# Plain gated layers: a fourth group of seven down products in place of three direct units of early rows

**Profile.** How to read it: one execution, slowest core, us unless ns; L and a number is a source line. 1 busy time by engine, 2 the same in 40 slices (tenths; PEclk the granted TensorE clock), 3 DMA queues, 4 the chain that set the end, 5 groups by cost and what they waited for, 6 DMA issues and landing times.

```text
span 2736.6 us, 46133 instructions
## 1 busy us (share of the span) xinstructions
PE 2727.2 (100%) x18546; PEld 2488.6 (91%) x18546; DVE 2058.6 (75%) x2754; ACT 1623.5 (59%) x2519; POOL 142.1 (5%) x160
## 2 busy tenths in 40 slices
PE   9999999999999999999999999999999999999999
PEld 8999987599999999999976799999987889999998
DVE  7778766767687787787757587787876746989968
ACT  6556644665566685565626565566754546666665
POOL 0000000000000000000000000000001100000000
PEclk9999999999999999999999999999999999999999
DMA  7776614037776327775331247765233323777651
GB/s 220 180 196 174 178 55 101 17 101 185 190 211 162 103 84 206 178 213 158 93 92 49 93 131 178 207 164 169 78 97 92 93 77 101 181 194 203 153 179 55
DMA packets 177139, 382.55 MB, mean 140 GB/s; under 512 B 35616, under 2 KB 80032, under 8 KB 176928
## 3 DMA queue, kind: packets, MB, share of 16 engines
q1 hardware_dynamic: 159216, 315.63, 37.1%
q0 software_dynamic: 17568, 63.97, 13.7%
q10 hardware_dynamic: 144, 0.00, 0.0%
HBM read 364.87 MB, written 12.58 MB: 138 GB/s over the span
## 4 chain that ended last, share of the span: by engine, by line
PE 99%; DVE 0%; DMA 0%; issue 0%; ACT 0%; SPq 0%; DVEq 0%
PE banks L742 31%; PE banks L743 31%; PE banks L744 31%; PE banks L1292 1%; PE banks L1314 1%; PE banks L1351 1%; PE banks L1303 1%; PE banks L1355 0%; PE banks L1341 0%; PE banks L781 0%; PE banks L1445 0%; DVE PT L3179 0%; PE banks L1274 0%; PE banks L1238 0%; DMA X<-in_x 0%
## 5 line engine op out<-in xcount | busy, mean ns | idle before, releaser
L742 PE MATMUL banks<-HH,WH 128*128 128x256 f32 (+1 forms) x3244 | 1015.8, 313 | 0.6 <-DVE HL L2284 0.4
L743 PE MATMUL banks<-HH,WL 128*128 128x256 f32 (+1 forms) x3244 | 1010.9, 312 | 0.0
L744 PE MATMUL banks<-HL,WH 128*128 128x256 f32 (+1 forms) x3244 | 1010.7, 312 | 0.0
L742 PEld LDWEIGHTS banks<-HH,WH 128*128 128x128 f32 x3244 | 619.1, 191 | 43.6 <-issue 8.3
L743 PEld LDWEIGHTS banks<-HH,WL 128*128 128x128 f32 x3244 | 619.2, 191 | 34.7 <-issue 1.0
L744 PEld LDWEIGHTS banks<-HL,WH 128*128 128x128 f32 x3244 | 619.1, 191 | 34.1
L588 DVE TENSOR_TENSOR WL<-raw,WH 128x1024 fp32r<-128x1024 f32 (+1 forms) x308 | 370.5, 1205 | 215.6 <-ACT WH L583 214.4
L583 ACT ACTIVATE WH<-raw 128x1024 fp32r<-128x1024 f32 (+1 forms) x308 | 319.3, 1040 | 291.7 <-DVE raw L2527 121.9
L742 PE MATMUL banks<-SH,WH 128*128 128x256 f32 x1472 | 416.7, 283 | 0.8 <-issue 0.8
L743 PE MATMUL banks<-SH,WL 128*128 128x256 f32 x1472 | 416.6, 283 | 0.0
L744 PE MATMUL banks<-SL,WH 128*128 128x256 f32 x1472 | 416.6, 283 | 0.0
(11 more groups left out here) (341 smaller groups left out, 3666.8 us busy)
## 6 DMA issues: line engine op xcount, KB each, us to landing
extra_raw<-in_w_quarters SPq DMA_DIRECT2D x96, 512.0 KB, 4.3
raw<-in_w_quarters SPq DMA_DIRECT2D x48, 512.0 KB, 4.8
raw<-in_w_in SPq DMA_DIRECT2D x46, 512.0 KB, 3.7
spare_raw<-in_w_quarters SPq DMA_DIRECT2D x36, 512.0 KB, 4.1
extra_raw<-in_w_quarters POOLq DMA_DIRECT2D x36, 512.0 KB, 7.4
raw<-in_w_down SPq DMA_DIRECT2D x30, 512.0 KB, 3.7
extra_raw<-in_last_quarters SPq DMA_DIRECT2D x26, 512.0 KB, 4.3
raw<-in_w_quarters POOLq DMA_DIRECT2D x24, 512.0 KB, 6.0
```

The costliest lines, as they stand in the source:

```text
L742: e.matmul(o, wh, ah, start=start, stop=False, skip_group_check=skip)
L743: e.matmul(o, wl, ah, start=False, stop=False, skip_group_check=skip)
L744: return e.matmul(o, wh, al, start=False, stop=stop, skip_group_check=skip)
```

**Starting point.**

| | before |
|---|---|
| time, median of 3 | 2737.84 us |
| profiled execution: its own time | 2738.5 us |
| profiled execution: span | 2736.6 us |
| TensorE busy | 2727.2 us (100%) |
| VectorE busy | 2058.6 us (75%) |
| ScalarE busy | 1623.5 us (59%) |
| share of TensorE in the chain that ended last | 99% |
| granted TensorE clock of the core | 1.00 |
| DMA, mean over the span | 140 GB/s |

**Computes.**

```python
def swiglu(x, w_gate, w_up, w_down):
    return (jax.nn.silu(x @ w_gate) * (x @ w_up)) @ w_down   # 1024 -> 2816 -> 1024

for i in range(DEPTH):                                        # DEPTH = 2
    h = rmsnorm(x, g_ffn1_pre[i])
    x = x + 0.5 * rmsnorm(swiglu(h, w1_gate[i], w1_up[i], w1_down[i]), g_ffn1_post[i])
    x = x + mixer(x)
    h = rmsnorm(x, g_ffn2_pre[i])
    x = x + 0.5 * rmsnorm(swiglu(h, w2_gate[i], w2_up[i], w2_down[i]), g_ffn2_post[i])
    x = x + embedding_layer(x)
# a block of the second kind follows; its gated layer has a convolution and width 3072
```

**Modification.** In the plain gated layers (`four_down`) one early unit is left, rows 8 and 9 of one half; rows 10 to 15 of that half go into a fourth group of seven products after the third, with three row pairs in place of four (`first = 1`). The orders of ScalarE and VectorE around it are rewritten (`*_short_rows`, `*_of_four`), the four quarters of the fourth group are added to its half's banks, as those of the first group are, and the seeds of the other half's banks are spread over the fourth group. The layer of the second block keeps its three groups. The core of the diff; the rest passes on the order of units, the slots of the parked sums and the places of results:

```diff
@@ -109,14 +109,26 @@
     return (FF2 if s > 8 else FF) // 256
 
 
+def four_down(s):
+    return s < 9
+
+
+def early_units(s):
+    return 1 if four_down(s) else 4
+
+
 def seven_groups(s):
-    return range(2, gated_groups(s) + 3)
+    return range(2, gated_groups(s) + 3 + four_down(s))
+
+
+def down_groups(s):
+    return range(gated_groups(s), gated_groups(s) + 3 + four_down(s))
 
 
 def down_half(s, g):
 
     n = gated_groups(s)
-    return n % 2 if g == n else 1 - n % 2
+    return n % 2 if g in (n, n + 3) else 1 - n % 2
 
 
 class Weights:
...
                          self.rows(up, l, kp * 256, 2, g * 256 + shift, 256))
-        for kp in range(4):
+        for kp in range(early_units(s)):
             self.add((s, "early", kp),
                      self.rows(down, l, (DOWN_SEVEN + 2 * kp) * P, 2, down_half(s, gated_groups(s)) * 512, 512))
-        for g in seven_groups(s)[-3:]:
+        for g in down_groups(s):
             for ph in range(PHASES):
                 self.add((s, "seven", g, ph))
         for k in range(DOWN_WHOLE, width // P):
...
 
-            return two((R, RP)[t]) if g == gated_groups(s) + 2 else quadrant(t, m)
+            n = gated_groups(s)
+            if g < n + 2:
+                return quadrant(t, m)
+            return two((R, RP)[t]) if m else C[:, t, 0, :].rearrange("p (c t) -> p c t", c=2)
 
         def quarter_out(s, g, t, m):
 
...
             b = group_banks(min(g, n - 1))
-            return (b[3], b[1], b[2]) if g == n + 1 else tuple(b[:3])
+            return (b[3], b[1], b[2]) if g in (n + 1, n + 3) else tuple(b[:3])
 
         def seven_free(s, g):
 
             n = gated_groups(s)
             if g <= n:
                 return group_free(s, g - 2 if g < n else n - 1)[:3]
-            first = [vec.at("evacuated", s, (n - 1) % 2, 3)] if g == n + 1 else [act.at("c21", s, n)]
-            return [first, [act.at("c11", s, g - 1)], [vec.at("c12", s, g - 1)]]
+            first = [vec.at("evacuated", s, (n - 1) % 2, 3)] if g == n + 1 else [act.at("c21", s, g - 2)]
+            second = [vec.at("half_added", s, 0, 0)] if g == n + 3 else [act.at("c11", s, g - 1)]
+            return [first, second, [vec.at("c12", s, g - 1)]]
 
         def row_sums(tile, i):
 
...
-            late = g == gated_groups(s) + 2
+            late = g > gated_groups(s) + 1
             base = DOWN_SEVEN if late else 0
+            first = 1 if g == gated_groups(s) + 3 else 0
 
...
-                    for kp in range(4):
+                    for kp in range(first, 4):
...
-                                    opens and up == kp == 0, kp == 3, not (opens and up == 0))
+                                    opens and up == 0 and kp == first, kp == 3, not (opens and up == 0))
...
-            for g in seven_groups(s)[-3:]:
+            for g in down_groups(s):
                 tensor_seven(e, s, g)
-            added = [[vec.at("quarter_added", s, t, m) for t in range(2)] for m in range(2)]
+            last = n_groups + 3 if four_down(s) else n_groups
+            added = [[vec.at("quarter_added", s, last, t, m) for t in range(2)] for m in range(2)]
...
-                             early + late[2:] + late[:2], False)
+                             late + early if four_down(s) else early + late[2:] + late[:2], False)
...
-            for kp in range(4):
+            for kp in range(early_units(s)):
...
-        def scalar_seed(e, s, i):
+        def scalar_seed(e, s, i, *waits):
 
             n = gated_groups(s)
             for t in range(2):
                 e.wait_ge(*vec.at("half_added", s, t, i // 2))
-            e.wait_ge(*act.at("c21", s, n + 1))
+            for wait in waits:
+                e.wait_ge(*wait)
             e.activation(ps[group_banks(n - 1)[i]][:], C[:, i % 2, i // 2, :], ACT.Copy).then_inc(*act.done(("seed", s, i)))
 
         def scalar_ffn(e, s):
...
                 if g == n - 1:
-                    scalar_hidden_high(e, s, 10)
-                    scalar_hidden_high(e, s, 11)
+                    for k in (0, 2) if four_down(s) else (10, 11):
+                        scalar_hidden_high(e, s, k)
                 split_high(e, after_seven(s, g, 2))
                 if not conv:
                     scalar_silu_half(e, s, g, 0)
-            scalar_early_rows(e, s)
-            scalar_down_seven(e, s, n)
-            scalar_down_seven(e, s, n + 1)
-            scalar_down_seven(e, s, n + 2)
+            if four_down(s):
+                scalar_short_rows(e, s)
+            else:
+                scalar_early_rows(e, s)
+            for g in range(n, n + 3):
+                scalar_down_seven(e, s, g)
+            if four_down(s):
+                scalar_last_down_seven(e, s, n + 3)
             for k in range(DOWN_WHOLE + 2, 2 * n):
                 for row in range(2 * k - DOWN_WHOLE - 2, min(2 * k - DOWN_WHOLE, 2 * n)):
                     scalar_hidden_high(e, s, row)
...
+        def scalar_short_rows(e, s):
+
+            n = gated_groups(s)
+            scalar_c21(e, s, n - 1)
+            scalar_hidden_high(e, s, 4)
+            scalar_hidden_high(e, s, 6)
+            scalar_row_sum_high(e, s, 0)
+            split_high(e, W[s, "seven", n, 2])
+            scalar_row_sum_high(e, s, 1)
+            for k in range(1, DOWN_SEVEN, 2):
+                scalar_hidden_high(e, s, k)
+            scalar_silu_half(e, s, n - 1, 1)
+            scalar_row_sum_high(e, s, 2)
+            scalar_row_sum_high(e, s, 3)
...
+            if four_down(s) and g == n:
+                scalar_hidden_high(e, s, 10)
+                scalar_hidden_high(e, s, 12)
             if g == n + 1:
                 scalar_late_sum_high(e, s, 0)
                 scalar_late_sum_high(e, s, 1)
-            if g < n + 2:
+                if four_down(s):
+                    for k in (14, 11, 13, 15):
+                        scalar_hidden_high(e, s, k)
+            if four_down(s) or g < n + 2:
                 split_high(e, after_seven(s, g, 2))
...
+        def scalar_last_down_seven(e, s, g):
+
+            x, y, z = seven_banks(s, g)
+            split_high(e, W[s, "seven", g, 3])
+            scalar_copy(e, s, g, "p1", 0, x, third(y), seven_free(s, g)[1][0])
+            split_high(e, W[s, "seven", g, 4])
+            scalar_seed(e, s, 0)
+            scalar_copy(e, s, g, "q5", 1, z, Q5C[:], vec.at("c22", s, g - 1))
+            split_high(e, W[s, "seven", g, 5])
+            scalar_copy(e, s, g, "u2", 2, x, place(s, g, 0, 1), vec.at("half_added", s, 0, 1))
+            split_high(e, W[s, "seven", g, 6])
+            scalar_copy(e, s, g, "c11", 3, y, place(s, g, 0, 0), act.at("seed", s, 0))
+            split_high(e, W[s, "down", DOWN_WHOLE])
+            scalar_seed(e, s, 1, act.at("c11", s, g))
+            scalar_copy(e, s, g, "u3", 4, x, place(s, g, 1, 1), vec.at("half_added", s, 1, 1))
+            split_high(e, W[s, "down", DOWN_WHOLE + 1])
+            scalar_hidden_high(e, s, DOWN_WHOLE)
+            scalar_hidden_high(e, s, DOWN_WHOLE + 1)
+            scalar_seed(e, s, 2, vec.at("c12", s, g))
+            scalar_copy(e, s, g, "c21", 6, x, place(s, g, 1, 0), act.at("seed", s, 1))
+            scalar_seed(e, s, 3, act.at("c21", s, g))
 
...
+                    if four_down(s):
+                        vector_row_sum(e, s, 2)
...
-                    vector_hidden_low(e, s, 10)
-                    vector_hidden_low(e, s, 11)
+                    for k in (0, 2) if four_down(s) else (10, 11):
+                        vector_hidden_low(e, s, k)
...
-            vector_early_rows(e, s)
-            vector_first_down_seven(e, s, n)
-            vector_second_down_seven(e, s, n + 1)
-            vector_third_down_seven(e, s, n + 2)
+            if four_down(s):
+                vector_short_rows(e, s)
+                vector_first_of_four(e, s, n)
+                vector_second_down_seven(e, s, n + 1)
+                vector_third_of_four(e, s, n + 2)
+                vector_fourth_of_four(e, s, n + 3)
+            else:
+                vector_early_rows(e, s)
+                vector_first_down_seven(e, s, n)
+                vector_second_down_seven(e, s, n + 1)
+                vector_third_down_seven(e, s, n + 2)
...
+        def vector_short_rows(e, s):
+
+            n = gated_groups(s)
+            vector_half_scale(e, s, n - 1, 1)
+            vector_weight_sum(e, s, n, 2)
+            vector_hidden_low(e, s, 4)
+            vector_hidden_low(e, s, 6)
+            split_low(e, W[s, "seven", n, 2])
+            vector_row_sum_low(e, s, 0)
+            vector_row_sum(e, s, 3)
+            vector_row_sum_low(e, s, 1)
+
+        def vector_first_of_four(e, s, g):
+
+            split_low(e, W[s, "seven", g, 3])
+            for k in range(1, DOWN_SEVEN, 2):
+                vector_hidden_low(e, s, k)
+            split_low(e, W[s, "seven", g, 4])
+            vector_half_hidden(e, s, g - 1, 1)
+            vector_row_sum_low(e, s, 2)
+            split_low(e, W[s, "seven", g, 5])
```

(94 more changed lines are left out.)

**After the run.** Change in run time: +0.99%.

The changed kernel takes 2765.16 us (median of 4 runs, 2763.59 to 2769.18) against 2737.80 us before (4 runs): 27.4 us more, a ratio of 1.0099 with a 95% interval of 1.0082 to 1.0117. It is slower; the forecast was 2735.3 us with 2740.0 us as its upper end.

The account below looks back on a forecast made before the run. The prediction took TensorE to bound the plain gated layers before and after. From 2737.8 us it took off 4.9 us of TensorE work and added 2.4 us of lateness, giving 2735.3 us, range 2732.6 to 2740.0 us.

Parts of the forecast that it names:

- TensorE's own sum: Per plain layer: 16.3 us of matmuls removed, 15.1 us added; 1.2 us less, 4.9 us for four layers, a ceiling.
- VectorE's extra work: Plain layers: four more weight splits, two weight sums, four adds and two subtractions, some 11 us more per layer.
- the sum's price for lateness: First down group: VectorE late by 0.2 to 1 us at two products; 0.6 us per layer, 2.4 us in all.
- over the whole tail there is room: Plain layer's tail: VectorE has time for the added work, being busy 13.1 of 19 us between 252 and 271 us.
- the way to 2744 us: VectorE and ScalarE over 2.6 us late per first down group, fourth group's seeds delaying last rows; slower by over 0.2%: 0.20.

**Why the prediction was wrong.**

The words of this part: a slot is the usual distance between the starts of two matmuls, a gap is what is over it where TensorE waits (more than 0.2 us), and wider slots are the smaller rest.

What was right: TensorE's own sum. Dropping three early units and adding a fourth group saves 72 slots of 0.227 us and costs 126 of 0.120 us, 1.2 us per layer; in the first layer the 7.6 us of loss add up with these 1.2 us taken off. VectorE's extra work was put at 11 us per layer; its busy time grew by 42.6 us over four layers, 10.7 us each. That VectorE would be late by 0.2 to 1 us at the fourth and fifth products of the first down group was about right too: a gap of 0.3 us at the fifth.

The step that failed is the sum's price for lateness: 0.6 us per layer, for VectorE in the first down group alone. Every other place, ScalarE and the transfers stood at nothing, because "over the whole tail there is room". Measured in the profiled execution, TensorE's gaps are 6.2 to 7.2 us per layer and its slots are wider by another 2 to 3 us. The main cause of the 27.4 us is that TensorE, which has no gap in these down stages before the change, waits at six places in each plain layer for operations that stand late in the fixed programs of ScalarE and VectorE (and for 0.3 us at a seventh): putting these operations earlier, with no work taken away, regained 18.8 us (2765.2 to 2746.4 us). The remaining 8.6 us come from weight blocks summed by DMA that arrive too late once those waits are gone: with these sums left out of the down groups of the plain layers, so that the first terms alone serve as weights, the reordered kernel took 2737.6 us, a ratio of 1.0001 (0.9991 to 1.0011) to the kernel before. Its gaps are 8.6 us fewer than with the sums.

Point by point:

- The first down group was followed for VectorE alone. The larger wait there, 1.5 us, was on ScalarE: the copy that frees a bank stood behind four high parts, an activation and two row sums. With that copy put ahead of the last three of them alone the kernel took 2759.8 us, 5.4 us less than the change as it is. ScalarE's added work, 24.6 us over the four layers, had no term in the sum.
- The opening of the third group was not followed at all: the room "over the whole tail" was read from 13.1 busy us of 19 in one stretch, and from 292 to 312 us VectorE was busy for 17.28 of 20 us before the change. The three low parts that had moved out of the early stretch were placed near the end of VectorE's order for the second group and came 2.1 us late in each layer, although VectorE had been idle for 3.9 us between 261.4 and 276.2 us of the first layer.
- That wait cost more than itself. After it the mean granted clock is 0.64 in the stretch from 284 to 288 us of the first layer, with 256-column slots of 0.21 us for 0.120 us; with the wait taken away the granted clock of the whole run was 1.00, and the wider slots fell from 2.2 to 3.2 us per layer to 1.0 to 1.2 us. The clock didn't fall behind every such wait: with only the last rows reordered it fell in two layers of four, and the slots there were wider by 2.6 and 2.7 us against 1.3 us in the other two. From these figures a fall costs about 1.4 us, an estimate. The forecast had no term for the clock. By the Trainium skill's page "TensorE: Matmul & The Clock Gate" (section "What's actually happening") the clock is gated to 1.2 GHz by default and activity releases it to 2.4 GHz; 256 columns at the lower level would be 213 ns, an estimate from that figure, and the slots of 0.21 us agree with it. At full clock the same page's rule (section "Wait — 56ns, not 53.3ns?") of columns over 2.4 GHz plus 2.5 ns would give 109 and 216 ns, an estimate; here the slots are 120 and 227 ns, and the measurement decides.
- The last rows' seeds were named only as part of the way to 2744 us, beside a first down group that is more than 2.6 us late. Most of that way came true, with 2.4 us of gaps in the first group and 1.7 us per layer at the passage to the last rows; the opening of the third group and the clock were not in it. With that passage alone reordered the kernel took 2759.1 us, 6.1 us less.
- Transfers were not in the sum at all. The change reads 8.4 MB more. Taking away the 2.1 us wait alone regained only 2.7 us by the median (2762.5 us, with executions from 2759.7 to 2767.0): ScalarE's waits for down weights in the extra slots (`extra_raw`) rose from 7.7 to 27.9 us, and TensorE waited later instead.

VectorE's lack of time as the cause is refuted as far as the run without the DMA sums goes: with all of VectorE's added work it kept TensorE within 0.6 to 1.1 us of gaps per layer, at the time of before. It isn't faster, since its 2.9 us of gaps and 2.2 us more of wider slots over the four layers use up the 4.9 us that TensorE saves. The kernel before has such DMA sums in its down groups too, and TensorE doesn't wait for them. What stays open is whether the sums arrive late because two transfers follow each other (3.8, then 7.6 to 8.3 us in one layer), because the DMA engines are loaded (share 0.89 from 272 to 292 us, 0.82 there before the change), or because the first of the two starts only when VectorE has freed its slot; and the runs show no kernel with the full computation that is faster than the one before.

**What to carry to other kernels.**

Where one engine bounds the kernel and the others feed it, saving some of its matmuls at the price of more feeding work pays only if every operation that feeds it still comes in time at its own place. So follow each semaphore to the end of the stage, on all engines and on the transfers, and don't go by the mean of busy shares. Here 1.2 us saved per layer is less than a single wait of 2 us, and such a wait often cost TensorE's clock as well. When waits are taken away, expect the next supplier behind them: removing the largest single wait alone gave back 2.7 us by the median, no more than removing smaller ones (5.4 and 6.1 us).

**What was not expected of the hardware.**

- After a TensorE wait of 2.0 us (2.1 us from start to start), with TensorE busy all the time just before it, the mean granted clock fell to 0.64 in the stretch from 284 to 288 us, and 256-column slots went from 0.120 to 0.21 us until 286.8 us; with that wait alone taken away all four executions had a granted clock of 1.00. Waits of 1.3 us in the same layer left it at 1.00, and so did one of 1.5 us with another order. Not every wait of 2.0 us was followed by a fall: in the profiled executions it was all four with the change as it is, three of four with the first group's copy put earlier, two of four with the last rows reordered, and three of four where another order brought a wait of 2.0 us before the last rows. What decides it stays open.
- A 512 KB transfer that adds to its destination took 7.6 to 8.3 us from issue to landing in the loaded stretch, against 3.8 us for the plain one just ahead of it; over the kernel after, the medians for these weights in the extra slots are 7.4 us and 4.0 us, and over the kernel before 6.1 us and 4.8 us.
